# Sums over partitions of the adaLN modulation: from ones-matmuls and a turn per group to a block-transposing VectorE reduction and a gather per portion

## The diff under test

The ones-matmuls, the copies and the turns are removed. After the last multiply-add of a group VectorE runs one `reduce_sum` with `apply_transpose` over `mac_acc`: it transposes 32 by 32 blocks and adds along what were the partitions of a block, so that for each group of 32 partitions one partial sum per channel is left, written into a table `mac_parts` (in the space of `probs_t`). Once per portion (four of the five; the first portion goes another way) TensorE adds the four groups of partitions and gathers the columns into bank 7 with four matmuls by a picking matrix of 128 by 32. What waited for the ones-matmuls to free `mac_acc` now waits for the reduction.

```diff
+        mac_parts = probs_t[:, :, :].rearrange("p a b -> p (a b)")[:, 0:2 * 4 * MOD_CHUNKS].rearrange("p (s b) -> p s b", s=2)
...
                 at_unit = u0 + int(pace * (i + 1)) + 2
-                sum_after.setdefault(at_unit, []).append(g)
-                copy_after.setdefault(at_unit + 1, []).append(g)
-                turn_after.setdefault(at_unit + 3, []).append(g)
+                fold_after.setdefault(at_unit, []).append(g)
+                for at_portion in PORTIONS:
+                    if at_portion != (0, "in") and portion_group(*at_portion) == g:
+                        gather_after[at_unit + 2] = at_portion
...
-            def sum_macs(u):
...
-                    for j in range(4):
...
-                        mm = pe.matmul(bank[6][32 * j:32 * j + 32, 0:n], const("ones")[:, 0:32], acc, start=True, stop=True)
...
-            def turn_macs(u):
...
-                    if 1 in group_streams(g):
-                        for b in range(2):
-                            mm = pe.matmul(bank[7][:, c + 4 * b:c + 4 * b + 4], mac_rows[g % 2][:, b * P:(b + 1) * P], const("pick8")[:, 0:8:2],
-                                           start=True, stop=True)
-                    else:
-                        mm = pe.matmul(bank[7][:, c:c + 8], mac_rows[g % 2][:, 0:P], const("pick8"), start=True, stop=True)
...
+            def gather_macs(u):
...
+                mac_folded.wait(pe, g)
+                for q in range(4):
+                    rows = slice(32 * q, 32 * q + 32)
+                    into = bank[7][rows, 2 * r0:2 * r1].rearrange("p (c s) -> p c s", s=2)[:, :, 0:n]
+                    part = mac_parts[:, 0:n, 4 * r0:4 * r1].rearrange("p s (c q) -> p c s q", q=4)[:, :, :, q]
+                    mm = pe.matmul(into, const("pick32"), part, start=True, stop=True)
+                mac_gathered.done(mm, at_portion)
...
-            def copy_rows(u):
...
-                    act.activation(mac_rows[g % 2][:, 0:n], bank[6][:, 0:n], ACT.Copy).then_inc(mac_rows_copied, 1)
...
                         multiply_add(u0 + 4 * i + j)
+                        fold_macs(u0 + 4 * i + j)
...
+            def fold_macs(u):
+
+                for g in fold_after.get(u, ()):
+                    at_block = 4 * MAC_GROUPS[g][1]
+                    n = len(group_streams(g))
+                    mac_dve.wait(dve, (g, DC - 1))
+                    if n == 2:
+                        mac_pool.wait(dve, (g, DC - 1))
+                    mac_folded.done(dve.reduce_sum(mac_parts[:, 0:n, at_block:at_block + 4 * GROUP],
+                                                   mac_acc[g % 2][:, 0:n, :].rearrange("p s (b r) -> p s b r", r=32), AX_X,
+                                                   apply_transpose=True), g)
```

More of the change, by code:

```diff
@@ L73 @@
 _at = 0
-for _name, _w in (("ident", 128), ("ones", 128), ("pick2", 2), ("pick8", 8), ("blockones", 128), ("rot", 128), ("swap", 128), ("trif", 384),
+for _name, _w in (("ident", 128), ("ones", 128), ("pick2", 2), ("pick32", 32), ("blockones", 128), ("rot", 128), ("swap", 128), ("trif", 384),
                   ("trib", 384), ("maskf", 384), ("maskb", 384), ("wmask", 512), ("nvalid", 256), ("nneg", 256),
@@ L79 @@
 CONSTS = _at
-FIRST_CONSTS = CONST_COLS["pick8"][1]
+FIRST_CONSTS = CONST_COLS["pick32"][1]
 def constants():
@@ L95, in constants @@
     put("pick2", (p % 32 == np.arange(2)[None, :]).astype(np.float32))
-    put("pick8", (p == 16 * np.arange(8)[None, :]).astype(np.float32) * (np.arange(8)[None, :] % 2 == 0))
+    put("pick32", (p % 32 == np.arange(32)[None, :]).astype(np.float32))
     put("blockones", (p // HD == f // HD).astype(np.float32))
@@ L395, in build @@
         mac_scaled = signal("mac_scaled")
-        mac_summed = signal("mac_summed")
-        mac_turned = signal("mac_turned")
-        mac_rows_copied = ctx.enter_context(nc.semaphore("mac_rows_copied"))
+        mac_folded = signal("mac_folded")
+        mac_gathered = signal("mac_gathered")
         mod_turned = ctx.enter_context(nc.semaphore("mod_turned"))
@@ L668, in mac_scratch @@
             return (scores[:, 0, :], scores[:, 1, :], probs[:, 0, :], probs[:, 1, :])[k % 4]
-        mac_rows = (probs[:, 2, :], probs[:, 3, :])
-        mac_after, sum_after, copy_after, turn_after, mac_slot = {}, {}, {}, {}, {}
+        mac_parts = probs_t[:, :, :].rearrange("p a b -> p (a b)")[:, 0:2 * 4 * MOD_CHUNKS].rearrange("p (s b) -> p s b", s=2)
+        mac_after, fold_after, gather_after, mac_slot = {}, {}, {}, {}
         for (l, ffn), groups in MAC_PHASES.items():
@@ L1031, in run_on @@
                     pe.matmul(bank[5][:, 0:2 * P], const("ident"), cst[:, 0:2 * P], start=True, stop=True)
-            def sum_macs(u):
-                for g in sum_after.get(u, ()):
-                    n = GROUP * P // 2 if 1 in group_streams(g) else P
-                    mac_dve.wait(pe, (g, DC - 1))
-                    if 1 in group_streams(g):
-                        mac_pool.wait(pe, (g, DC - 1))
-                    if g > 0:
-                        pe.wait_ge(mac_rows_copied, g)
-                    for j in range(4):
-                        if 1 in group_streams(g):
-                            acc = mac_acc[g % 2][:, j % 2, :].rearrange("p (b h c) -> p b h c", b=2, h=2)[:, :, j // 2, :]
-                        else:
-                            acc = mac_acc[g % 2][:, 0, j * P:(j + 1) * P]
-                        mm = pe.matmul(bank[6][32 * j:32 * j + 32, 0:n], const("ones")[:, 0:32], acc, start=True, stop=True)
-                    mac_summed.done(mm, g)
@@ L1050, in turn_macs @@
-            def turn_macs(u):
[L1052 to L1062, removed]
-                        for b in range(2):
-                            mm = pe.matmul(bank[7][:, c + 4 * b:c + 4 * b + 4], mac_rows[g % 2][:, b * P:(b + 1) * P], const("pick8")[:, 0:8:2],
-                                           start=True, stop=True)
-                    else:
-                        mm = pe.matmul(bank[7][:, c:c + 8], mac_rows[g % 2][:, 0:P], const("pick8"), start=True, stop=True)
-                    mac_turned.done(mm, g)
+            def gather_macs(u):
+                at_portion = gather_after.get(u)
+                if at_portion is None:
+                    return
+                l, portion = at_portion
+                r0, r1 = PORTIONS[at_portion][0:2]
+                g = portion_group(l, portion)
+                n = len(group_streams(g))
+                vectors.wait(pe, {(0, "gate"): (0, "in"), (0, "rest"): (0, "gate"), (1, "in"): (0, "rest"), (1, "rest"): (1, "in")}[at_portion])
+                mac_folded.wait(pe, g)
[5 more added lines that the diff above has]
+                mac_gathered.done(mm, at_portion)
@@ L1087, in up @@
                         product(*at(u0, j, i), bank[j][:, 0:n], DC, h_rhs(n))
-                        turn_macs(u0 + 4 * i + j)
-                        sum_macs(u0 + 4 * i + j)
+                        gather_macs(u0 + 4 * i + j)
             def between(l, name, d):
@@ L1174, in down @@
                         product(u0 + d, 0, (0, 0), bank[4 + d % 2][:, cols], rows, inner_rhs)
-                    turn_macs(u0 + d)
-                    sum_macs(u0 + d)
+                    gather_macs(u0 + d)
                     between(l, (ffn, part), d)
@@ L1535, in body @@
                             copy_residual(4 * i + j - 4)
-                        copy_rows(u0 + 4 * i + j)
                 for i in range(PARTS[part][1] // 2):
                     body(i)
-            def copy_rows(u):
[L1542 to L1546, removed]
-                    act.activation(mac_rows[g % 2][:, 0:n], bank[6][:, 0:n], ACT.Copy).then_inc(mac_rows_copied, 1)
             def copy_residual(at_bank):
@@ L1589, in scale_rows @@
                             if g >= 2:
-                                mac_summed.wait(act, g - 2)
+                                mac_folded.wait(act, g - 2)
                             dst = mac_acc[g % 2][:, 1, :]
@@ L1631, in block_splits @@
                     scale_rows(u0 + d)
-                    copy_rows(u0 + d)
             def prepare(l, step, i):
@@ L2023, in multiply_add @@
                     if h == 0 and g >= 2:
-                        mac_summed.wait(dve, g - 2)
+                        mac_folded.wait(dve, g - 2)
                     for k in (2 * h, 2 * h + 1):
@@ L2063, in add_block @@
                     multiply_add(u0 + d)
+                    fold_macs(u0 + d)
                 if halved:
@@ L2137, in modulation_vectors @@
                 else:
-                    mac_turned.wait(dve, portion_group(l, portion))
+                    mac_gathered.wait(dve, (l, portion))
                 if (l, portion) == (1, "in"):
```

## What the kernel has to compute

```python
def layer(x, xc, c_act, cc_act, lp, cos, sin, with_ctx):
    mod = (c_act @ lp['w_mod'] + lp['b_mod']).reshape(c_act.shape[0], 1, 9, D_MODEL)
    modc = (cc_act @ lp['w_mod'] + lp['b_mod']).reshape(9, D_MODEL)
    m = lambda i: mod[:, :, i]
    mc = lambda i: modc[i]
    ada = lambda t, g, shift, scale: rms_norm(t, g) * (1 + scale) + shift
    ffn = lambda t, pre: swiglu(t, lp[pre + '_w_gate'], lp[pre + '_w_up'], lp[pre + '_w_down'])
    x = x + 0.5 * m(2) * ffn(ada(x, lp['norm_ffn1'], m(0), m(1)), 'ffn1')
    xc = xc + 0.5 * mc(2) * ffn(ada(xc, lp['norm_ffn1'], mc(0), mc(1)), 'ffn1')
    ...
```

## Where the time went without the edit

| | |
|---|---|
| time, median of 3 runs | 2188.58 us (2187.95 to 2188.64) |
| span of the profiled execution | 2186.5 us |
| TensorE matmuls (PE) busy | 2146.8 us, 98% |
| VectorE (DVE) busy | 1447.5 us, 66% |
| ScalarE (ACT) busy | 1022.0 us, 47% |
| GpSimd (POOL) busy | 616.9 us, 28% |
| PE share of the chain that ended last | 90% |

### One profiled run, no edit

One profiled execution on the slowest core, in us unless ns is written; L12 is line 12 of the kernel. 1 busy time (PEld: TensorE's weight loads), 2 busy tenths in 40 slices (PEclk: granted clock), 3 DMA queues, 4 the chain that ended last, 5 costly groups with the idle time before them and its releaser, 6 DMA issues.

```text
span 2186.5 us, 32383 instructions
## 1 busy us (share of the span) xinstructions
PE 2146.8 (98%) x12181; PEld 1793.6 (82%) x12181; DVE 1447.5 (66%) x2042; ACT 1022.0 (47%) x1621; POOL 616.9 (28%) x615
## 2 busy tenths in 40 slices
PE   7999999999999999999999999999999999999998
PEld 4888878987766778987888898888889887889997
DVE  4887887775577456876676784445448858776555
ACT  4544445554455543553344453222235556645444
POOL 0566566402000036344444420000003201261000
PEclk9999999999999999999999999999999999999999
DMA  9476675633343354745545464444546445576564
GB/s 305 149 221 189 171 216 162 177 94 90 97 116 88 90 171 130 207 143 162 155 147 175 128 197 145 145 142 148 153 125 165 116 121 153 152 206 175 184 187 135
DMA packets 471966, 340.64 MB, mean 156 GB/s; under 512 B 13226, under 2 KB 437654, under 8 KB 471686
## 3 DMA queue, kind: packets, MB, share of 16 engines
q1 hardware_dynamic: 441312, 238.06, 37.6%
q0 software_dynamic: 29056, 96.35, 15.1%
q10 hardware_dynamic: 1446, 4.19, 0.5%
HBM read 326.96 MB, written 12.36 MB: 155 GB/s over the span
## 4 chain that ended last, share of the span: by engine, by line
PE 90%; DVE 5%; ACT 2%; issue 2%; DMA 1%; POOL 0%; SPq 0%; DVEq 0%; ACTq 0%; POOLq 0%
PE bank L832 20%; PE bank L833 20%; PE bank L837 19%; PE bank L900 4%; PE bank L910 4%; PE bank L901 3%; PE bank L984 2%; PE bank L990 2%; PE bank L985 2%; DVE w_lo L801 1%; PE bank L1358 1%; PE bank L1334 1%; PE bank L1125 1%; PE bank L1132 1%; PE bank L1126 1%
## 5 line engine op out<-in xcount | busy, mean ns | idle before, releaser
L801 DVE TENSOR_TENSOR w_lo<-raw,w_hi 128x1024 fp32r<-128x1024 f32 (+1 forms) x442 | 583.5, 1322 | 527.3 <-PE bank L837 312.6
L791 ACT ACTIVATE w_hi<-raw 128x1024 fp32r<-128x1024 f32 (+1 forms) x442 | 461.7, 1045 | 621.3 <-PE bank L833 289.2
L832 PE MATMUL bank<-h_hi,w_hi 128*128 128x512 f32 (+1 forms) x1728 | 601.5, 360 | 2.7 <-DVE X L2047 1.5
L833 PE MATMUL bank<-h_lo,w_hi 128*128 128x512 f32 (+1 forms) x1728 | 592.5, 355 | 0.0
L832 PEld LDWEIGHTS bank<-h_hi,w_hi 128*128 128x128 f32 x1728 | 326.5, 189 | 58.9 <-issue 11.8
L837 PE MATMUL bank<-h_hi,w_lo 128*128 128x512 f32 (+1 forms) x1728 | 367.1, 355 | 0.0
L833 PEld LDWEIGHTS bank<-h_lo,w_hi 128*128 128x128 f32 x1728 | 326.7, 189 | 45.4 <-issue 1.0
L837 PEld LDWEIGHTS bank<-h_hi,w_lo 128*128 128x128 f32 x1728 | 291.5, 189 | 45.5
L832 PE MATMUL bank<-inner_hi,w_hi 128*128 128x256 f32 (+1 forms) x654 | 206.2, 337 | 0.0
L833 PE MATMUL bank<-inner_lo,w_hi 128*128 128x256 f32 (+1 forms) x654 | 203.3, 332 | 0.0
L2470 POOL DMA_DIRECT2D wm<-in_w_mod_dram x128 | 92.6, 724 | 362.0 <-DVE gstage L2031 159.3
(11 more groups left out here) (305 smaller groups left out, 3483.3 us busy)
## 6 DMA issues: line engine op xcount, KB each, us to landing
wm<-in_w_mod_dram POOLq DMA_DIRECT2D x128, 512.0 KB, 4.0
raw<-in_w_in_dram SPq DMA_DIRECT2D x108, 512.0 KB, 3.9
raw<-in_ffn_w_down_dram SPq DMA_DIRECT2D x94, 512.0 KB, 3.9
raw<-in_ffn_w_gate_dram SPq DMA_DIRECT2D x88, 512.0 KB, 4.1
raw<-in_ffn_w_up_dram SPq DMA_DIRECT2D x88, 512.0 KB, 4.0
raw<-in_w_out_dram SPq DMA_DIRECT2D x24, 512.0 KB, 4.1
raw<-in_ffn_w_down_dram SPq DMA_DIRECT2D x24, 384.0 KB, 3.9
raw<-in_w_branch_dram SPq DMA_DIRECT2D x16, 512.0 KB, 4.6
```

What stands on the lines that cost most here:

```text
L791: act.activation(w_hi[w_slot[n]][:, 0:unit.rows, :], raw[unit.slot][:, 0:unit.rows, :], ACT.Copy).then_inc(hi_made, 1)
L801: dve.tensor_tensor(w_lo[w_slot[n]][:, 0:unit.rows, :], raw[unit.slot][:, 0:unit.rows, :], w_hi[w_slot[n]][:, 0:unit.rows, :].bitcast(F32) ...
L832: pe.matmul(psum, w_hi[s][:, k, :], hi, start=(k == 0), stop=False)
L833: mm = pe.matmul(psum, w_hi[s][:, k, :], lo, start=False, stop=False)
```

## On the chip

Faster: a run takes 1.1% less time than it did.

The changed kernel takes 2163.36 us (median of 4 runs, 2162.38 to 2165.17) against 2188.61 us: 25.3 us less, ratio 0.9886, 95% interval 0.9872 to 0.9900. The profiled execution has a span of 2160.6 us, 25.9 us less than before.

What follows compares the result with a forecast made beforehand. The prediction took TensorE to bound the kernel where the change acts. Removing 35.4 us of matmuls, less 3.2 for gathers, left 32 us net; with 2 us added for late w_lo it forecast 2158 us, between 2151 and 2170.

Steps and rivals of the forecast that it cites:

- prices of sum and turn: At TensorE's unit boundaries: with two streams a sum costs 0.77 us and a turn 0.47, together 1.24 for each of 24 groups.
- guess for one stream: At TensorE's boundaries for the eight groups with one stream: sum and turn together cost 0.7 us each, 5.6 us in all.
- price of the gathers: On TensorE: four gathers of four small matmuls each cost at most 0.8 us each, 3.2 us in all, without waiting.
- Two units before: At the gathers: the table they read was finished two units before, so they don't wait.
- length of VectorE's reduction: On VectorE: one reduction of 128x1024 per group takes at most 1.4 us, 20 us in the window from 80 to 400 us.
- the way to the other side: From 80 to 400 us: transposing reductions take some 5 us each, TensorE waits for w_lo, end near 2200 us; slower: 0.04.
- nearly all of the reductions hides: On VectorE from 80 to 400 us: most of 20 us fits into free time; late w_lo costs 2 us in all.
- every microsecond taken out of TensorE's order comes off the end: From 80 to 400 us: TensorE, busy 319.88 of 320 us, passes every saving on while VectorE stays ahead; net 32 us.

## Looking back

### Why the prediction was right in direction and in most of its terms, and where its gain was too high

The prediction said 2158 us: 35.4 us of matmuls leave TensorE's order, 3.2 us of gathers come back, and 2 us are lost because VectorE's reductions don't hide altogether. The kernel took 2163.36 us against 2188.61, a gain of 25.3 us where some 30 were predicted.

**The main cause of the gain** is the time that the ones-matmuls and the turns took in TensorE's order between two units. For the ones-matmuls it is shown by putting them alone back beside the new reductions: 2183.23 us against 2163.36 for the changed kernel, 19.9 of the 25.3 us (their two traces are 20.9 us apart, of which 1.7 lie in a later start of the first unit that no run explains, and 19.2 behind it). The turns were not put back; their part, 0.46 us at a boundary, is read from the two traces. At one boundary with the ones-matmuls the distance of starts was 2.81 us before, is 2.04 without them and 2.81 with them put back.

**The prices of sum and turn were right.** The prediction read 0.77 us for a sum and 0.47 for a turn with two streams from three boundaries; over all places the traces show 0.74 to 0.81 and mostly 0.42 to 0.48. Its guess for one stream, 0.7 us for both together, was 0.8 (0.57 + 0.23). Its 35.4 us for the removal should have been 36.4.

**The price of the gathers was right in sum by luck.** The prediction said 3.2 us and no wait, as a table is finished two units before it is gathered. They cost 3.3 us, but the first waited 1.1 us for the reduction (119.44 to 120.67 us, the gather at 120.82). "Two units before" was read from the program, where the reduction stands at an earlier unit; VectorE came to it only when TensorE was two units on, and there the two met. The other three cost 0.42 to 0.66, less than the 0.8 assumed for each, and that made up for the wait.

**The length of VectorE's reduction was right**, 1.23 us against an estimate of at most 1.4, so the way to the other side (some 5 us each, an end near 2200 us) didn't come up.

**The step that failed is that nearly all of the reductions hides, with 2 us lost in all, and with it the step that every microsecond taken out of TensorE's order comes off the end.** Both rested on an average: VectorE busy for 258 of 320 us, so 62 free. In one sweep of the first SwiGLU block (eight units with 128x768 weight blocks, of which six lie at 261 to 287 us), VectorE was already busy for 26.39 of 26.60 us before the change. It sets the pace there: from one `w_lo` to that of five units later it took 23.43 us before and 23.35 with the sums and turns gone and the reductions replaced by tiny copies. From the unit ahead of this sweep to the first behind it the lead of the changed kernel (how much earlier than before a unit comes) fell from 4.73 to 2.40 us, though two sums and three turns, worth 3.0 us, had been taken out: 5.3 us lost in this one sweep. They are of two kinds, each about half:

- With all reductions replaced by tiny copies the lead over these units grew by 0.36 us only (6.41 to 6.77), so 2.6 of the 3.0 us taken out of TensorE's order are lost without any reduction: TensorE comes earlier and waits for VectorE.
- The other 2.7 us are gone when the reductions are. Six units of the sweep took 27.9 us without their two reductions, 29.0 with one and 30.0 with both, so each is paid with about its own length; 0.5 us more lie at the boundary ahead of these six units.

The most visible wait is not a cost of its own. The reduction at 259.46 us pushed `w_lo` under an add of GpSimd (2.32 us in place of 0.95), TensorE waited 2.37 us for the bank that the next add into X frees, and the clock that it was granted then fell to 0.74 in a window of 4 us. With only that reduction replaced by a copy the kernel was 4.0 us ahead of the changed one at this unit, and 1.0 us at the end of the sweep.

**How large that is.** With all reductions replaced by copies of 16 values the kernel took 2158.51 us: they cost 4.9 us, against the 2 predicted. Besides the 2.7 us in the sweep the traces show 1.13 at the first gather and 0.43 and 0.36 at two single units. With only the reduction at 259.46 us replaced the kernel took 2162.05 us, since 3.0 of the 4.0 us that it gained up to the stall were lost again within the next four units. With every reduction made twice it took 2173.20 us, and all that it lost was lost before 400 us; the last 18 reductions hide, doubled or not. There, under the second block of the first layer and the first of the second, the prediction's reasoning holds.

**The sum again**, by the two traces: 36.4 us removed, 3.3 for the gathers, 5.3 lost in the sweep, 1.0 as the first unit starts later; 26.8, where the lead at the last unit is 26.1 us. The remaining 0.7 us are a balance: 1.6 us lost in pieces of 0.3 to 0.6 at four single units (0.8 of it, at two of them, is gone when the reductions are), and 0.99 us gained at one unit late in the kernel, which no run explains. Nor does a run say why the first unit starts 1.0 us later; the changed kernel loads 24 more columns of constants ahead of it, but the start also varies (0.9 to 1.2 us later in three of the runs, 2.7 in the one with the ones-matmuls put back).

### What to carry to other kernels

Price something small between two large products by the distance of starts over the boundary, with and without it, not by its busy time: busy rows overlap and showed 0.64 us where the boundary lost 0.77. Before work moves to an engine with free time, look at the free time in each stretch where the work will lie, in windows of a few units. An average of 81% busy hid a sweep at 99%, and there most of the new work was paid for, and the old work had cost almost nothing.

### What the runs showed of the hardware

- A reduction on VectorE with a transpose of 32 by 32 blocks took 1.23 us for 128 by 1024 and 0.70 us for 128 by 512 values, where a plain one over 128 by 512 took 0.69 us (from another memory, the matmul's banks). Here the transpose costs nothing that can be seen.
- `w_lo` in the sweep, a VectorE subtraction of two operands in SBUF, 128 by 768, took 0.95 us alone and 2.32 us while GpSimd added in SBUF. The Trainium skill, GPSIMD Engine Reference, Specifications, says that GpSimd's interfaces to SBUF are shared with VectorE and contend with its instructions that have two inputs there; the trace agrees.
- After TensorE's wait of 2.37 us the granted clock was 0.74 in the window of 4 us, and distances of 0.85 to 0.95 us in place of 0.47 show that part of it ran at 1.2 GHz, not 2.4. In the kernel with the reductions doubled a wait of the same length, 2.39 us at the same unit, was followed by normal distances and a clock of 1.00:

```profile
266.00:270.00 4.00, 1.61 (x8) 0.99 (x7) 3.96 (x6) 1.48 (x3) 3.10 (x2) 1.00 0.61 172
270.00:274.00 4.00, 4.00 (x19) 3.23 (x18) 4.00 (x5) 1.96 (x3) 2.88 (x3) 1.00 0.46 128
```

  Its longest wait, 4.04 us, was followed by a window at 0.50:

```profile
290.00:294.00 4.00, 3.83 (x9) 3.07 (x10) 3.96 (x7) 0.72 (x1) 2.07 (x4) 0.50 0.56 143
```

  The twelve matmuls by `w_hi` that follow took 5.29 us there (290.17 us to the first by `w_lo` at 295.46) against 2.90 after the wait of 2.39 us. That second loss was kept: the six units took 4.9 us more than in the changed kernel for 2.5 us more of reductions. In the changed kernel the same twelve matmuls took 4.45 us after the wait of 2.37, but VectorE set the pace of the sweep, and at its end nothing of that loss is seen. What decides the clock between two waits of equal length the runs don't show.
